# Moving half of a gated convolution ahead of the attention sweep and three output-projection tiles into it, on eight Trainium2 cores

### What is the reference?

```python
D_MODEL, SEQ, DEPTH, D_FF = 1024, 2048, 4, 2816

def attn_shortconv_mixer(h, w_in, q_g, k_g, conv_w, w_out, tables):   # layers 0 and 2
    proj = h @ w_in
    q, k, v, gate_b, gate_c, conv_in = jnp.split(proj, splits, axis=-1)
    q = apply_axial_rope(rmsnorm(q.reshape(B, S, 8, 64), q_g), tables)
    k = apply_axial_rope(rmsnorm(k.reshape(B, S, 2, 64), k_g), tables)
    attn_out = gqa_block_attention(q, k, v)                    # (B,S,512)
    conv_out = gate_b * dwconv3(gate_c * conv_in, conv_w)      # (B,S,512)
    return jnp.concatenate([attn_out, conv_out], axis=-1) @ w_out

def conv_ffn(h, w_up, conv_w, w_down):
    up = dwconv3(h @ w_up, conv_w)
    u, gt = jnp.split(up, 2, axis=-1)
    return (jax.nn.gelu(gt, approximate=True) * u) @ w_down

for i in range(DEPTH):
    h = rmsnorm(x, g[0])
    mix = attn_shortconv_mixer(...) if i % 2 == 0 else pool_mixer(...)
    x = x + rmsnorm(mix, g[1])
    x = x + rmsnorm(conv_ffn(rmsnorm(x, g[2]), ...), g[3])
```

### What was edited?

Convolution chunks 0 and 1 are issued in the head, tile by tile after that tile's keys and values, at a rank 1000 later; there the plain copies and scalings go to ACT instead of DVE. Chunks 2 and 3 stay in the fill. The output projection of tiles 0, 1 and 2 goes into the fill, with the norms of tiles 0 and 1; the adds to `xT` there go to POOL. After the sweep come the second part of tile 2's post-norm and tile 3's projection, which begins with the seven input chunks that do not need the last head pair. Tile 3's post-norm and the pre-norms of tiles 2 and 3 are handed as a side task to the first up-projection. `RATE` is 2.1. The scheduler's costs of the sweep's matmuls, the weight ring's choice of free place, buffer places, the offset of `hT` (1 to 16 elements) and the token boundaries of the pooling layer (680, 1368 to 672, 1360) change too.

```diff
-        self.hT = P.alloc(NCH * self.HW, BF16, "hT")
+        self.hT = P.alloc(NCH * self.HW + 16, BF16, "hT")
     def ht(self, c, t0, t1):
-        return self.hT(c * self.HW + t0 + 1, c * self.HW + t1 + 1)
+        return self.hT(c * self.HW + t0 + 16, c * self.HW + t1 + 16)
-    OB = (0, 680, 1368, 2048)
+    OB = (0, 672, 1360, 2048)
-        heads = (0, 686, 1374, 2048)
+        heads = (0, 672, 1360, 2048)
 # rope
-            self.ts("dve", t1(0, 512), self.bank(b1), self.pc(gname), ALU.mult)
+            if ahead[0]:
+                self.act(t1(0, 512), self.bank(b1), AF.Copy, scale=self.pc(gname))
+            else:
+                self.ts("dve", t1(0, 512), self.bank(b1), self.pc(gname), ALU.mult)
+        def conv_in(zz, tt, wgc, wci):
+            b1, b2 = cb(), cb()
+            yield from proj(b1, wgc, t0)
+            g = ctm()
+            if ahead[0]:
+                self.act(g(0, 512), self.bank(b1), AF.Copy)
+            else:
+                self.copy("dve", g(0, 512), self.bank(b1))
+            yield from proj(b2, wci, t0)
+            self.tt("dve", zz(1 + t0, 1 + t0 + 512), self.bank(b2), g(0, 512), ALU.mult)
+
+        def conv_out(c, zz, tt, wgb):
...
+        EARLY = (4, 5, 6, 7, 0, 1, 2)
+
+        def out_shadow(tt, ev):
+            for d in range(NCH):
+                wsl = wout_get(d)
+                yield from mixed(6, wsl, t0, EARLY + (3,), True, True)
+                self.w_release(wsl)
+                sq = nsq()
+                evv = ev[d](0, 512)
+                self.copy("dve", evv, self.bank(6))
+                self.tt("pool", sq(0, 512), evv, evv, ALU.mult)
...
+        def settle(tt, ev, sbank, gained):
+            r = rsq(sbank, 1.0 / D)
+            yield 1
+            for d in range(NCH):
+                if gained:
+                    self.tt("dve", evv, evv, r(0, 512), ALU.mult)
+                    self.ev_free = d + 1
+                else:
+                    self.stt("dve", evv, evv, self.pc(f"g{li}_1", d), r(0, 512), ALU.mult, ALU.mult)
+                self.tt("pool", xv, xv, evv, ALU.add)
+                yield 1
+        def out_last(ev):
+            for d in range(4):
+                held.append(wout_get(d))
+                drain(mixed(d, held[d], t0, EARLY, True, False))
+            for d in range(4):
+                drain(mixed(d, held[d], t0, (3,), False, True))
+                self.w_release(held[d])
+                finish(d, d)
...
+        def closing(ev):
+            yield from settle(3, ev, 6, True)
+            yield from self.prenorm(f"g{li}_2", 2 * 512, 512)
+            yield from self.prenorm(f"g{li}_2", 3 * 512, 512)
+        def conv_head(upto):
+                heads["w"] = [[win_get(5), win_get(9), win_get(13)], wx]
+            P.bias = 1000
+            while heads["n"] <= upto:
+                tt = heads["n"]
+                for c in range(2):
+                    zz, w = (z, z2)[c], heads["w"][c]
+                    drain(conv_in(zz, tt, w[0], w[1]))
+                    if tt > 0:
+                        drain(conv_out(c, zz, tt - 1, w[2]))
+                    if tt == 3:
+                        drain(conv_out(c, zz, 3, w[2]))
+                heads["n"] += 1
+            P.bias = 0
         for tt in range(4):
             if li == self.layers[0]:
                 drain(self.prenorm(f"g{li}_0", tt * 512, 512, u=3))
             elif tt == 2:
                 self.drain()
+                conv_head(1)
...
+            if li == self.layers[0] or tt >= 2:
+                conv_head(tt)
         def rest():
             have[0] = 1
-            yield from conv(0)
-            yield from conv(1)
+            yield from conv(2)
             yield from queries(2)
             have[0] = 2
-            yield from conv(2)
+            yield from conv(3)
             yield from queries(3)
             have[0] = 3
-            yield from conv(3)
         def outs():
-            while landed[0] < 1:
-                yield
-            yield from outproj(0, (6,), 7, True, evs[0])
+            for tt in range(3):
+                while landed[0] < tt + 1:
+                    yield
+                yield from out_shadow(tt, ev0)
+                if tt < 2:
+                    yield from settle(tt, ev0, 7, False)
+                    yield from norm_shadow(tt)
-        RATE = 2.75
+        RATE = 2.1
 # qk_step
-                        cost=10.0 if hh == 0 else None)
+                        cost=90.0 if hh == 0 else 315.0)
 # pv_step
-                        pt(hh * 512, hh * 512 + 512), kc == 0, kc == 15)
+                        pt(hh * 512, hh * 512 + 512), kc == 0, kc == 15, cost=227.0)
         drain(fill)
         self.act_bias = 0
-        for tt in range(1, 4):
-            drain(outproj(tt, (0, 1, 2, 3, 4), 5 + tt % 3, False, evs[tt % 2]))
+        drain(settle(2, ev0, 7, False))
+        out_last(ev1)
+        self.side = closing(ev1)
+        self.ev_free = 0
+        self.light = True
+        self.pull(1)
```

More of the change, by code:

```diff
@@ L543, in __init__ @@
         self.wp = P.alloc(2048, BF16, "wp")
-        self.hsave = P.alloc(128, F32, "hsave")
+        self.hsave = P.alloc(NCH * 24, F32, "hsave")
         self.w_init()
@@ L551, in __init__ @@
         self.act_off = o
-        o += 30720
+        o += 30272
         self.ev_off = o
@@ L560, in __init__ @@
         self.actb = P.alloc_at(self.act_off, NFC * WMAX, BF16, "act")
-        WB = WMAX + 16
+        WB = WMAX + 24
         off = self.mix_off
         offs = [off + 4 * WB * q for q in range(4)]
-        assert off + 16 * WB <= SB_END
+        assert off + 16 * WB <= SB_END, off + 16 * WB - SB_END
         self.sets = [P.alloc_at(v, WB, F32, "hs") for v in offs]
@@ L725, in w_fill @@
             lo = self.w_head
-            if lo + size > self.WRING_BYTES:
-                lo = 0
+            wrapped = 0
+            while wrapped < 2:
+                if lo + size > self.WRING_BYTES:
+                    lo = 0
+                    wrapped += 1
+                hit = [b for (a, b, _, _) in self.w_items.values() if lo < b and a < lo + size]
+                if not hit:
+                    break
+                lo = max(hit)
+            if wrapped == 2:
+                break
             hi = lo + size
-            if any(not (hi <= a or lo >= b) for (a, b, _, _) in self.w_items.values()):
-                break
             key = (lo, ncols)
@@ L757, in build @@
         for c in range(NCH):
-            self.memset("pool", self.hT(c * self.HW, c * self.HW + 1), 0.0)
-            self.memset("pool", self.hT(c * self.HW + S + 1, c * self.HW + S + 2), 0.0)
+            self.memset("pool", self.ht(c, -1, 0), 0.0)
+            self.memset("pool", self.ht(c, S, S + 1), 0.0)
         for li in self.layers:
@@ L865, in pool_part @@
             else:
-                self.copy("pool", h(0, 8 + keep), self.hsave(c * 16, c * 16 + 8 + keep))
+                self.copy("pool", h(0, 8 + keep), self.hsave(c * 24, c * 24 + 8 + keep))
             if k == 2:
@@ L873, in pool_part @@
             if k < 2:
-                assert b1 - o1 + 8 <= 16
-                self.copy("pool", self.hsave(c * 16, c * 16 + b1 - o1 + 8), at(h, o1 - 8, b1))
+                assert b1 - o1 + 8 <= 24
+                self.copy("pool", self.hsave(c * 24, c * 24 + b1 - o1 + 8), at(h, o1 - 8, b1))
             if w == 2:
@@ L1024, in attn_mixer @@
         convT = P.alloc_at(self.ev_off, 4 * S, BF16, "convT")
-        z = P.alloc_at(self.ev_off + 16384, S + 2, F32, "z")
+        z = P.alloc_at(self.ev_off + 16416, S + 2, F32, "z")
+        z2 = P.alloc_at(self.ev_off + 8192, S + 2, F32, "z")
+        wx = [P.alloc_at(A + 4096 * k + 2048, 1024, BF16, "wx") for k in range(3)]
         VW = 16 * 2 * 128
-        V = self.ev_off + 24608
+        V = self.ev_off + 24640
         vaug = P.alloc_at(V, VW, BF16, "vaug")
-        assert V + 8192 <= SB_END and A + 30720 <= self.ev_off
-        offs = [A + 24576, A + 26624, A + 28672] + [self.ev_off + 16384 + 2048 * k for k in range(4)] + [self.wp.off]
+        assert V + 8192 <= SB_END and A + 28672 <= self.ev_off
+        offs = [A + 24576, A + 26624, self.tmp_off + 14336] + [self.ev_off + 16416 + 2048 * k for k in range(4)] + [self.wp.off]
         ev0 = [P.alloc_at(v, 512, F32, "ev") for v in offs]
@@ L1033, in attn_mixer @@
         ev1 = [P.alloc_at(v, 512, F32, "ev") for v in offs]
-        evs = [ev0, ev1]
         small = [P.alloc_at(self.tmp_off + 2048 * k, 512, F32, "tmp") for k in range(8)]
@@ L1039, in attn_mixer @@
         so = PL.off[f"scw{e}"]
-        early = small[:5] + [ev0[2], ev0[7]]
-        tmps = [early]
+        tmps = [small[:5]]
         def ntmp():
@@ L1054, in rsq, with cb, ctm @@
             return lambda c0, c1, p0=0, p1=128: self.bank(bank, c0, c1, p0, p1)
-        fill_banks = (6, 7)
-        lead_banks = (0, 1, 2, 3, 4, 5)
-        turn = [0, lead_banks]
+        fill_banks = [(4, 5)]
+        ahead = [True]
+        ctmp = [ev0[2], ev0[7]]
```

(105 more changed lines are left out.)

### What does the profiler show before the change?

One profiled execution on the slowest core, in us unless ns is written; L12 is line 12 of the kernel. 1 busy time (PEld: TensorE's weight loads), 2 busy tenths in 40 slices (PEclk: granted clock), 3 DMA queues, 4 the chain that ended last, 5 costly groups with the idle time before them and its releaser, 6 DMA issues.

```text
span 3209.2 us, 45301 instructions; the slowest of 8 cores (3193.4 to 3209.2 us)
## 1 busy us (share of the span) xinstructions
PE 2936.1 (91%) x17688; PEld 1617.7 (50%) x17688; DVE 1827.0 (57%) x2215; ACT 1781.9 (56%) x2227; POOL 1355.7 (42%) x1396
## 2 busy tenths in 40 slices
PE   3899997899999999999979999889999999999997
PEld 1322222566566565666643222246665656656665
DVE  2755544745757384655556555557283756737282
ACT  3588885535546464545446888664354545544342
POOL 2301115434657466534351110354364565734252
PEclk7999998999999999999999999999999999999999
DMA  7311124566555565666662111356654656557685
GB/s 165 67 16 22 17 30 70 101 107 106 87 94 93 83 106 81 108 104 110 108 97 50 24 23 16 48 89 109 105 94 78 106 85 101 96 88 135 106 150 104
DMA packets 97412, 270.84 MB, mean 84 GB/s; under 512 B 10800, under 2 KB 10800, under 8 KB 97200
## 3 DMA queue, kind: packets, MB, share of 16 engines
q0 software_dynamic: 85536, 244.36, 48.0%
q1 hardware_dynamic: 11664, 23.58, 2.4%
HBM read 503.82 MB, written 8.39 MB: 160 GB/s over the span
## 4 chain that ended last, share of the span: by engine, by line
PE 70%; ACT 10%; DVE 8%; issue 6%; POOL 3%; DMA 2%; SPq 1%; POOLq 0%; ACTq 0%; DVEq 0%
PE ps L611 70%; DVE ug L646 4%; ACT pt L626 3%; ACT ug L626 2%; ACT sq L626 2%; POOL xT L636 2%; SPq L682 1%; ACT L626 1%; ACT ps L626 1%; DMA w<-w_up 1%; ACT ev L626 1%; DVE hT L646 0%; DVE xT L636 0%; POOL tmp L636 0%; DVE ev L646 0%
## 5 line engine op out<-in xcount | busy, mean ns | idle before, releaser
L611 PE MATMUL ps<-hT,w 128*128 128x346 bf16 (+2 forms) x9536 | 1595.6, 322 | 102.5 <-DVE ug L646 48.2
L611 PEld LDWEIGHTS ps<-hT,w 128*128 128x128 bf16 x9536 | 910.0, 99 | 671.5 <-issue 79.5
L646 DVE SCALAR_TENSOR_TENSOR ug<-ps,prm,ug 128x688 f32<-128x688 f32 (+1 forms) x1056 | 958.0, 925 | 327.1 <-ACT ug L626 309.5
L626 ACT ACTIVATE ug<-ps,prm 128x688 f32<-128x688 f32 (+1 forms) x528 | 434.5, 829 | 507.0 <-PE ps L611 503.2
L611 PE MATMUL ps<-act,w 128*128 128x344 bf16 (+1 forms) x4224 | 634.1, 309 | 8.9 <-DVE hs L646 3.2
L626 ACT ACTIVATE pt<-ps,cst 128x1024 bf16<-128x1024 f32 x512 | 558.5, 1115 | 120.3 <-PE ps L611 118.9
L636 POOL TENSOR_TENSOR act<-ug,ug 128x688 bf16<-128x688 f32 (+1 forms) x264 | 434.9, 1647 | 305.5 <-ACT ug L626 283.3
L611 PEld LDWEIGHTS ps<-act,w 128*128 128x128 bf16 x4224 | 411.8, 98 | 215.0 <-DVE hs L646 7.5
L626 ACT ACTIVATE sq<-ps 128x512 bf16<-128x512 f32 (+2 forms) x184 | 122.7, 671 | 464.9 <-PE ps L611 464.7
L611 PE MATMUL ps<-pt,vaug 128*128 128x512 bf16 x1024 | 306.1, 382 | 30.6 <-ACT pt L626 24.2
L736 POOL DMA_DIRECT2D w<-w_up x264 | 151.6, 574 | 302.4 <-PE ps L611 268.6
(11 more groups left out here) (82 smaller groups left out, 1960.1 us busy)
## 6 DMA issues: line engine op xcount, KB each, us to landing
w<-w_up POOLq DMA_DIRECT2D x264, 512.0 KB, 5.6
w<-w_dn POOLq DMA_DIRECT2D x192, 352.0 KB, 5.3
w<-w_in POOLq DMA_DIRECT2D x72, 256.0 KB, 4.6
w<-w_out POOLq DMA_DIRECT2D x64, 256.0 KB, 4.4
xT<-xT SPq DMA_DIRECT2D x32, 256.0 KB, 18.0
yT<-xT SPq DMA_DIRECT2D x16, 344.0 KB, 8.2
cos<-cosT SPq DMA_DIRECT2D x12, 256.0 KB, 3.7
sin<-sinT SPq DMA_DIRECT2D x12, 256.0 KB, 3.7
```

What stands on the lines that cost most here:

```text
L611: self.P.add("pe", lambda e: e.matmul(out.ap, lhsT.ap, rhs.ap, start=start, stop=stop), reads=[lhsT, rhs], writes=[out], cost=max(60.0, 2. ...
L626: op = self.P.add("act", lambda e: e.activation(out=out.ap, in_=in_.ap, func=func, **kw), reads=reads, writes=[out], cost=act_ns(out, len( ...
L646: self.P.add(eng, lambda e: e.scalar_tensor_tensor(out=out.ap, in0=in0.ap, scalar=sc, in1=in1.ap, op0=op0, op1=op1), reads=reads, writes=[ ...
```

### How long did it take before?

| what | value |
|---|---|
| median of 3 runs | 3226.74 us (3216.08 to 3297.83) |
| the profiled execution's own time | 3210.8 us |
| its span, slowest core | 3209.2 us |
| PE / DVE / ACT / POOL busy | 91% / 57% / 56% / 42% |
| layer 0: exponentials of the sweep begin, end | between 130 and 140 us, by 480 us |
| layer 2: exponentials of the sweep begin, end | between 1690 and 1700 us, between 2050 and 2060 us |
| PE's waits, 145 to 480 us | 11.7 us for exponentials, 2.3 us for others |
| PE's waits, 0 to 145 us | 24.4 us for squares on ACT, 18.0 us and 8.0 us for `tmp` and `hT` on DVE |

### Faster or slower?

New time over old: 0.988, so faster.

The changed kernel takes 0.988 of the time of before (95% interval 0.984 to 0.992). The profiled executions took 3182.7 us against 3210.8 us. So it is faster by about 1%: 28 us by the profiled executions, 38 us by the means behind the ratio (3221 and 3183 us), where 134 us were forecast. In some executions of either kernel the cores of one die were granted a lower clock, and on the chip of the last two experiments cores 0 to 3 did so with the kernel before too; the ratios leave such runs out, and those two experiments are read on cores 4 to 7.

What follows compares the result with a forecast made beforehand. PE was taken to pace the sweep and to starve behind it. Two attention layers of 78 + 9 - 20 = 67 us each, 134 us from 3227 us, gave 3093 us, with a range of 3055 to 3150 us.

Steps and rivals of the forecast that it cites:

- Tail: 78 us less per layer: From last exponential to the end of the first up-projection: about 122 us instead of some 200 us, per attention layer.
- The 200 us read off layer 0: Time before, from the sweep's end to the first up-projection's end: 298 matmuls left at 640 us, ending near 683 us.
- Sweep: paced by PE, 9 us less: Attention steps: the fill has 40 matmuls fewer, 9 us less per layer, with the exponentials still below PE's pace.
- The pace of 48 matmuls in 10 us: PE's pace taken for the sweep: 48 matmuls of 512 columns in 10 us, about 0.21 us each.
- Head: 20 us more per layer: Before the sweep: 192 more matmuls, 41 us of PE, mostly into gaps; 20 us more per layer with engine coupling.
- Odd starting columns of `hT`: In the up-projection, reading `hT` from odd starting columns should cost nothing.
- The way to the other side: Head grows 41 us and more, sweep waits for the single projection bank, first up-projection stretches by 25 us: about 3210 us.
- the forecast's four times 0.21 us: In the sweep, each matmul of 512 columns was taken to cost PE about 0.21 us.

Runs made afterwards that it cites:

- the last two experiments: The changed kernel with the scheduler's costs of before, plus all convolution in the fill (`RATE` 2.75): ratio 1.013; or plus `hT` starting at element 17: ratio 0.9807.

### Why was the prediction right in direction and wrong in size?

An attention layer has a head (keys, values and first queries, up to the tenth exponential), a sweep (the attention steps, with other matmuls as filler between them) and a tail (from the last exponential to the first up-projection matmul). The forecast was 3093 us, 134 us less; the profiled executions differ by 28 us. By stages, 109 us are missing: 43 us in sweep, tail and first up-projection together, 41 us in the heads, 26 us in the feed-forward stages behind.

The main cause, and the one that a single edit undoes: the scheduler let too little filler into the sweep, so that most of the output projection of the third 512-token tile, and in layer 2 also the second tile's norms, fell behind it. There the projection went through one PSUM bank (a place that matmuls write to), waiting each time for the copy out of it, and PE waited for weights and adds as well before the feed-forward part could begin. With nothing but the old costs of the sweep's matmuls given back to the scheduler, the kernel took 3151.8 us, a ratio to the kernel before of 0.981 instead of 0.988, and the tails were 17.6 us instead of 38.0 and 52.4. That is 31 of the 43 us. The heads are a second cause of nearly the same size: the convolution found few gaps there.

1. *Tail: 78 us less per layer, by assuming that the projections of three tiles would be over in the sweep.* That step failed: 113 and 122 projection matmuls ran behind the sweep where 64 were planned, and tail and first up-projection fell by 51 and 23 us (medians of the cores). With only the scheduler's old costs put back, 71 ran there, the tail was 17.6 us, as forecast (15 us of matmuls and 4 us of waiting), and tail and up-projection fell by 76 and 61 us. Two smaller errors remain. The 200 us read off layer 0 were taken for both layers, but layer 2's stage before was 192 us. And the first up-projection's 704 matmuls were put at 101 us, where they took 113 us even in that run.

2. *Sweep: paced by PE, 9 us less.* The pace of 48 matmuls in 10 us was read from 480 to 490 us, which lies behind the sweep: the last exponential of that core ended at 477 us. In the sweep PE did 45 in 10 us. The sweeps fell by 31 and 27 us, but not as a gain, for the work that they did not take ran behind them. In the kernel the list scheduler ranks attention first and puts filler only where its own costs show PE idle under an exponential (1.115 us). Told that a step needs 0.86 us of PE, it has gaps of 0.26 us; 256 of them hold about 300 matmuls of 0.216 us (an estimate from these numbers), and 303 and 300 were placed. Told about 0.66 us, it placed 357 and 364. With these old costs the sweep fell by 15 and 12 us, near the forecast. The bound is not a strict one: with the new costs and all of the convolution in the fill, 388 and 391 got in, probably because the sweep then waits for queries that stand behind the convolution in the fill; that was not tested.

3. *Head: 20 us more per layer, most of PE's new work in gaps.* That step failed: the heads grew by 33 and 47 us for 41 us of matmuls. With the convolution put back into the sweep (and `RATE` with it), and the heads otherwise as changed, they were 142.4 and 91.8 us, against 144.9 and 90.9 before, so the convolution alone is the cause. Layer 0's gaps took some 8 us of it, layer 2's none. Why, in layer 2, is read from kernel and trace and not tested: the gaps lie ahead of the point where the convolution can begin. In the kernel it is issued only when the previous layer's side work is drained; PE did 19 to 22 matmuls in 10 us from 1620 to 1640 us, and the second chunk's first matmul came at 1644 us, when PE was nearly full. An idle share of a stage was taken for room, without asking when the moved work can start.

4. *Odd starting columns of `hT`: nothing, a term put at zero without a reason.* Wrong: the matmuls of 346 columns took 149 instead of 147 ns from start to start, those of 338 columns 146 instead of 143. Times 5632 and 2816 that bounds it at 20 us. With `hT` starting one element later, the feed-forward stages gave 17 us back, while heads and tails took more than that again, so the kernel did not get faster by it. The 17 us are most of the net 20 us that the feed-forward stages had lost (26 us, less 6 us in the first up-projections); the few us that remain were not separated from the other changes (pooling boundaries, weight ring, buffer places).

5. *The way to the other side.* It named the full convolution in the head and the single bank. Both came, the bank behind the sweep and not in it. It did not see that the two halves of the change need each other. With the tail as before, and all else as changed, the kernel took 3207.9 us (ratio 0.998): without the new tail the rest, early convolution, new costs and odd start together, is worth nothing. With the convolution left in the sweep it took 3255.1 us (1.012), since none of the projections then got in; with the scheduler's old costs on top it was still slower than before (1.013). By stages, the measured gain came from the shorter tails (68 us), sweeps (58 us) and first up-projections (6 us), less 81 us of heads and 26 us in the later feed-forward stages.

### What carries over to other kernels?

Work that is to hide in a busy stage must be counted as instructions placed in it, in the order that was built, and not as a sum of idle time: look at what is left behind the stage. Where a list scheduler with strict ranks places the filler, the costs it is told are a control on how much filler goes in, and a cost nearer to the measured one can make the kernel slower: here 0.86 us for a step that measures 0.85 us gave a slower kernel than 0.66 us. Before giving work to a stage with gaps, ask when its inputs, weights and buffers are there; the gaps may all lie earlier.

### What did the runs show of the hardware?

A pair of score matmuls on 64 rows runs side by side (the second starts 3 ns behind the first, median) but is not free between matmuls on 128 rows. After, in order of time:

```profile
319.82 0.59 PE L611 MATMUL ps<-pt,vaug 128*128 128x512 bf16 x2
320.35 0.39 PE L611 MATMUL ps<-qT,kT 64*128 64x512 bf16 x2
320.67 0.39 PE L611 MATMUL ps<-qT,w 128*128 128x512 bf16 x1
320.90 0.59 PE L611 MATMUL ps<-pt,vaug 128*128 128x512 bf16 x2
321.43 0.39 PE L611 MATMUL ps<-qT,kT 64*128 64x512 bf16 x2
```

From the start of the second value matmul to that of the pair it is 0.312 us, and from the pair to a filler matmul behind it 0.319 us (medians), where two matmuls of 128 rows follow each other at 0.216 us. So a pair costs about 0.1 us on either side. A step's four matmuls then take 0.216 + 0.312 + 0.319 = 0.85 us, and the forecast's four times 0.21 us, counted where all matmuls have 128 rows, came out right by chance. The Trainium skill's page TensorEngine Tiling (Array Packing), under Key Properties, says that changing the tiling mode drains TensorE; the trace agrees, with 0.312 and 0.319 us at the changes against 0.216 us without one.

The start of a matmul's moving operand in SBUF matters a little: 2 to 3 ns of 147 and 143 ns when it begins at an odd bf16 column, as in point 4. The matmuls of 512 columns on `hT` bear this out the other way round, since they begin one column later: 216 ns after, where they start at an even column, 217 ns before and with `hT` one element later, where they start at an odd one (medians). The Trainium skill's page SBUF — State Buffer, under Operand start alignment, asks that an operand start at a multiple of its element size, which both starts do; the runs show both starts in use, at these two paces.
